# Where 31-tap convolution steps stand in VectorE's queue of an SSD scan

### What is the reference?

```
c = conf_a * sigmoid(conf_g)                       # 528 x 1024
c = depthwise_conv(c, w_conf_dw, b_conf_dw)        # 31 taps in each channel
c = silu(layer_norm(c, ...));  branch_conf = c @ w_conf_out
xbc = silu(depthwise_conv(xbc, w_ssm_conv, ...))   # 7 taps: xs, B, C
y = bidir_ssd(xs, dt, ..., B, C)                   # forward and backward chunked scan, 4 groups of 8 heads
y = rms_norm(y * silu(z));      branch_ssm = y @ w_ssm_out
h = h + (gates * branches) @ w_out;  h = h + expert_choice_ffn(rms_norm(h))
```

### What was edited?

The block of taps ahead of the state part goes away (14 in groups 0 to 2, 30 in group 3). Behind each of the four state updates stand 8 taps in groups 0 to 2 and 4 in group 3, where there were 6, 6, 6, 0 and 1, 1, 1, 0.

```diff
@@ -2049,7 +2049,6 @@
                     if g > 0 and t == 0:
                         gate_y(g - 1, NC - 1)
 
-                some_taps(14 if g < GROUPS - 1 else 30, 2 * g + 2)
                 for s, c in enumerate(range(NC - 1, 0, -1)):
                     t0, n = CHUNKS[c]
                     got(dve, ("sb", g, c))
@@ -2065,7 +2064,7 @@
                         ins = V_.tensor_tensor(dst, dst, PS[:, 6, :], ADD)
                     free(ins, ("sb", g, c))
                     dve.wait_ge(*freed(("sb", g, c)))
-                    some_taps((6 if g < GROUPS - 1 else 1) * (s < 3), 2 * g + 2)
+                    some_taps(8 if g < GROUPS - 1 else 4, 2 * g + 2)
                 for c, (t0, n) in enumerate(CHUNKS):
                     i = NC * g + c
                     F = FR[i % 2]
```

### What did one profiled run look like?

One profiled execution on the slowest core, in us unless ns is written; L12 is line 12 of the kernel. 1 busy time (PEld: TensorE's weight loads), 2 busy tenths in 40 slices (PEclk: granted clock), 3 DMA queues, 4 the chain that ended last, 5 costly groups with the idle time before them and its releaser, 6 DMA issues.

```text
span 2657.1 us, 42593 instructions
## 1 busy us (share of the span) xinstructions
PE 2522.0 (95%) x18335; PEld 1570.9 (59%) x18335; DVE 1097.1 (41%) x1514; ACT 816.4 (31%) x1353; POOL 347.4 (13%) x415
## 2 busy tenths in 40 slices
PE   8998899999989999998979979999999999999996
PEld 6755468887779898988869963333333333333332
DVE  4335456654439898986485440111111111111111
ACT  3256544443344555553454330010000000000001
POOL 0024011121102212121430100000000000000000
PEclk9999999999989999999989999999999999999998
DMA  5100168877745454546522549999999999999993
GB/s 207 68 32 1 52 232 300 284 282 265 271 156 191 139 196 148 197 147 191 154 96 102 222 154 404 401 400 400 397 393 397 399 396 398 395 394 394 403 407 119
DMA packets 129718, 676.36 MB, mean 255 GB/s; under 512 B 19300, under 2 KB 52068, under 8 KB 100228
## 3 DMA queue, kind: packets, MB, share of 16 engines
q1 hardware_dynamic: 56624, 554.81, 53.6%
q0 software_dynamic: 25632, 88.49, 9.8%
q10 hardware_dynamic: 47284, 30.42, 4.2%
HBM read 618.55 MB, written 55.12 MB: 254 GB/s over the span
## 4 chain that ended last, share of the span: by engine, by line
PE 78%; DVE 8%; DMA 6%; ACT 3%; issue 2%; POOL 1%; ACTq 1%; POOLq 0%; DVEq 0%; SPq 0%
PE PS L1125 37%; PE PS L815 11%; PE PS L997 4%; DMA arena<-w_proj 3%; PE PS L761 3%; PE PS L757 3%; PE PS L758 3%; PE PS L1002 2%; DMA ring<-ssd_sums 2%; PE PS L661 1%; PE PS L608 1%; ACT ring L1498 1%; PE PS L609 1%; PE PS L612 1%; PE PS L732 1%
## 5 line engine op out<-in xcount | busy, mean ns | idle before, releaser
L1125 PE MATMUL PS<-expert_ring_low,U 128*32 128x512 f32 x4608 | 509.7, 594 | 0.9 <-DVE U L2257 0.9
L1125 PE MATMUL PS<-expert_ring_high,U 128*32 128x512 f32 x4608 | 504.8, 592 | 0.0
L815 PE MATMUL PS<-XH,RINGF 128*128 128x264 f32 x2304 | 395.2, 290 | 9.6 <-ACT ring L1454 8.4
L1125 PEld LDWEIGHTS PS<-expert_ring_high,U 128*32 128x32 f32 x4608 | 148.0, 110 | 336.9 <-issue 335.8
L1125 PEld LDWEIGHTS PS<-expert_ring_low,U 128*32 128x32 f32 x4608 | 146.3, 110 | 332.7 <-issue 331.6
L815 PEld LDWEIGHTS PS<-XH,RINGF 128*128 128x128 f32 x2304 | 327.2, 191 | 17.8 <-ACT ring L1454 8.6
L815 PE MATMUL PS<-UH,RINGF 128*128 128x264 f32 x1152 | 236.1, 288 | 0.0
L2269 DVE TENSOR_TENSOR H<-H,PS 128x512 f32<-128x512 f32 x32 | 22.0, 688 | 440.0 <-PE PS L1125 424.5
L1989 DVE SCALAR_TENSOR_TENSOR H<-arena,par,H 128x528 f32<-128x528 f32 x240 | 187.5, 824 | 1.3
L815 PEld LDWEIGHTS PS<-UH,RINGF 128*128 128x128 f32 x1152 | 182.1, 192 | 0.0
L1685 ACT ACTIVATE H<-PS 128x512 f32<-128x512 f32 x32 | 19.1, 597 | 457.8 <-PE PS L1125 457.8
(11 more groups left out here) (348 smaller groups left out, 3680.6 us busy)
## 6 DMA issues: line engine op xcount, KB each, us to landing
expert_ring_low<-w_experts SPq DMA_DIRECT2D x96, 2048.0 KB, 11.6
expert_ring_high<-w_experts SPq DMA_DIRECT2D x96, 2048.0 KB, 11.2
arena<-w_proj POOLq DMA_DIRECT2D x72, 512.0 KB, 5.4
projection_low_parts<-PREL POOLq DMA_DIRECT2D x72, 512.0 KB, 4.2
ring<-w_proj SPq DMA_DIRECT2D x72, 512.0 KB, 3.7
RINGF<-projection_low_parts SPq DMA_DIRECT2D x72, 512.0 KB, 4.7
ring<-w_gu SPq DMA_DIRECT2D x11, 2048.0 KB, 9.8
ring<-ssd_sums ACTq DMA_DIRECT2D x32, 512.0 KB, 8.8
```

The source lines that it names most:

```text
L815: last = nc.tensor.matmul(PS[:, banks[i], 0:HT], w[:, k, :], x[:, k, lo:hi], start=start, stop=stop)
L1125: mm = nc.tensor.matmul(PS[QUAD * t:QUAD * t + QUAD, bank, :], stat(t), move(t), start=start, stop=stop)
```

### What were the times without the change?

| what | us |
|---|---|
| median of three runs | 2647.83 |
| the profiled execution, its own time | 2658.84 |
| span in the profile | 2657.1 |
| PE busy | 2522.0 (95%) |
| DVE busy | 1097.1 (41%) |
| ACT busy | 816.4 (31%) |
| POOL busy | 347.4 (13%) |

### What happened to the run time?

The edit cost 1.5% of the run time.

The changed kernel takes 2687.23 us, the median of five runs (2683.64 to 2690.50). The kernel before took 2646.45 us beside it (five runs, 2645.51 to 2658.84). The ratio is 1.0151, with an interval of 1.0134 to 1.0169: 40 us slower, between 35.5 and 44.7. The forecast was 33.3 us more, and 2681 us. The changed kernel's profiled execution took 2688.29 us, its span is 2686.5 us, and the mean granted clock 0.971, against 0.974.

What follows compares the result with a forecast made beforehand. PE was taken as the bound through groups 0 to 2, with DVE having little room. Groups 21.3 + group 3 4.0 + tail 8.0 = 33.3 us more, 2681 us; range for 8 in 10: 2665 to 2697 us.

Steps and rivals of the forecast that it cites:

- The block brings nothing by going: Ahead of the copy: removing the 14 or 30 taps starts no copy earlier, except by what POOL gains.
- the gain of 2.5 us from POOL: Group 0: POOL's first two products, freed of the taps, bring 2.5 of 3.2 us, so M1 ends 7.4 us later.
- M1 and its slack: Group 1, chunk 0: M1 ends 9.1 us later; slack is 1.5 us on the loads' side, 2.6 us on PE's.
- The whole chain behind the loads moves by that: Groups 0 to 2: loads, POOL's mask, XD, L2093 and PE's L968 all move by 6.1, 7.6 and 7.6 us.
- rival (b): Groups: loads land sooner, each group moves 2 us less, 15.3 us for three; 2668 us in all; chance 0.14.
- I count none: Groups, PE's new waits at L962: 2.0 us of lost clock each time fits into the wait at L968.
- rival (a): Groups: the lower clock behind PE's new waits costs 2.0 us four times, +8 us, 2689 us; chance 0.17.
- 21.3: Groups 0 to 2: sum of the chain's lateness, 6.1 + 7.6 + 7.6 us, with nothing caught up in the convolution part.
- Group 3: Four taps behind the last update make M1 later by 4.0 us, from 2.7 to 5; the other added taps are hidden.
- The tail: 17 more taps: first L2022 12.0 us later, new PE wait of 6.0 us, clock loss 2.0 us; 8.0 us in all.
- Rival (c): Groups: DVE's idle 6.5 us behind M1 takes up the taps; no slower, about 2646 us; chance 0.07.
- The chance of 0.89 for slower: Whole kernel: chance that the measured time is above 2661 us, slower by more than some 0.5%, 13 us.

Runs made afterwards that it cites:

- with the clock held up: Changed kernel with 7 unread matmuls of 512 columns added on PE ahead of its wait for M1 in chunk 0 of each group: 1.0094, +24.9 us.
- the groups alone: Kernel before with the change in groups 0 to 2 only, group 3 and the tail as before: 1.0109, +28.9 us.

### Why was the prediction right, and where its steps failed?

**The block brings nothing by going: right.** DVE's wait ahead of the copy grew to 12.52 us (about 13 was said), POOL's first products took 2.04 us, and the copy of group 0 came 0.76 us sooner by the distance from L815. In group 0 M1 ended 8.0 us later by that distance, where 7.4 was said: the gain of 2.5 us from POOL was put somewhat too high.

**M1 and its slack: right in size.** M1 of group 1 ends 8.75 us later (9.1 was said), and the loads leave 7.26 us later (7.6): the slack on that side was the 1.5 us that was read from the earlier trace rows. PE's new wait is 6.06 us (6.5).

**"The whole chain behind the loads moves by that": failed.** It moved by 4.4 us at POOL's mask in group 1, because the loads took 7.7 us in place of 10.6. In groups 0 to 2 they took 9.9 to 11.1 us in both profiles of the kernel before and 7.6 to 8.3 us in both of the changed kernel. That is the mechanism of rival (b), which named 2 us, and with the clock held up its price of 15.3 us for the three groups is near what was measured, 15.8 (17.5 without the wait for the gate sums). The prediction had taken for a constant a duration that went with what else the DMA engines carried: from issue to mask they moved 219 to 240 GB/s before and 128 to 139 GB/s in the changed kernel, where the two loads of 512 KB were nearly all of it. No run changed that traffic by itself.

**"I count none" of the clock in the groups: failed.** This is the mechanism of rival (a), and it was undersized as well. The argument was that 2.0 us of lost clock would fit into the wait at L968. But that wait rested on the late POOL. With POOL's chain ahead, PE was itself the late one: the wait at L968 is gone, and L2092 waits for PE's L957. And what is lost is not 2.0 us but 4.4 in the first profile (3.0 in the second, by 0.50 for five us and 0.91 for six). The 2.0 us had been read off behind a longer wait, after which PE started at 1235.69 us. The windows of the kernel before on both sides of the earlier trace rows are:

```profile
1229.50:1235.60 6.10, 0.00 (x0) 0.00 (x0) 6.10 (x10) 0.61 (x1) 0.00 (x0) 0.50 0.42 155
1239.70:1245.00 5.30, 5.30 (x46) 5.30 (x45) 0.00 (x0) 1.68 (x3) 3.54 (x4) 1.00 0.15 17
```

There the clock was at 0.50 from 1229.5 to 1239.7 us, and 6.2 of these 10.2 us fell into the wait, where they cost nothing. In group 1 of the changed kernel it was at 0.50 from 1009.7 to 1019.9 us, as long, but only 1.7 us of it fell into the shorter wait. The shorter wait left more of the low stretch to PE's work: 5.5 to 8.5 us in groups 0 to 2 of the two profiles, which costs half of that, 2.7 to 4.3 us. The Trainium skill, page "TensorE: Matmul & The Clock Gate", section "HAM oscillation — how this bites in real kernels", has matmuls behind each wait for data start at the lower clock. The waits of 5 to 6 us here agree (3.67 us for sixteen matmuls); behind waits of 1.8 to 2.0 us two of three did not (2.00 us).

The two failures have opposite signs, about 21.3 - 15.8 = 5.5 us too much and 9.6 us too little, so that 21.3 stands against 25.4 us (without the wait for the gate sums 3.8, 9.4 and 26.9). That the sum came near the result was in part luck: for the groups its account was wrong at two places that offset each other.

**Group 3: right**, 3.8 us at M1 against 4.0. **The tail: right in its own term**: the first L2022 ended 43.7 us behind the last L1971 in place of 31.8, 11.9 later (12.0 was said), the fourth output tile came 6.1 us later (6.0) behind a wait of 7.62 us, and the clock behind it was 0.65 for five us:

```profile
1426.00:1431.00 5.00, 5.00 (x28) 5.00 (x29) 3.37 (x4) 0.00 (x0) 0.00 (x0) 0.65 0.01 3
```

That is 5 x 0.35 = 1.75 us (2.0). Missing from the sum are the 2.8 us that group 3 lost between its chunks and the tail in the first profile, where the clock came back later behind unchanged waits.

So 33.3 + 4.1 (groups) + 2.8 (tail's start) - 0.4 (group 3 and tail, slightly lower than said) is 39.8 us, against 40.8 measured. It closes better than its terms are known, since single profiles of one kernel differ by 2 to 6 us over these stretches.

**Rival (c)** is excluded: the groups alone cost 28.9 us, and DVE still stood still for 64 - 58.70 = 5.3 us in the second stretch, where it had been 6.5: its idle time took up little of the taps. The chance of 0.89 for slower stood on the one thing that the runs bore out at every dose, that nothing hides a tap between the copy and M1.

### What carries over to other kernels?

Filler work on an engine that is idle 59% of the time is free only in particular waits. Before moving it, find the instruction behind it that another engine or a load waits for, and count slack there and not in busy time. And where a move makes the bounding engine wait for several us, add what its clock loses behind the wait, measured to the point where the clock is back at 1.00; a slack that absorbs it must not hang on the very chain that the move shifts.

### What was not expected of the hardware?

- Giving TensorE seven matmuls (14 records, 6.17 us) that nobody reads, in a wait of 6.06 us, made the changed kernel 14.6 us faster (four such places).
- With unchanged work and unchanged waits (6.6 and 2.7 us), the granted clock returned to 1.00 some 7 us earlier or later: 0.50, 0.50, 0.87, 1.00 in one kernel and 0.50, 0.50, 0.50, 0.61 in the other. What decides this was not found out.
- The clock was at 0.50 for 10.2 us around a wait of 8.37 us and, as long, around one of 6.06 us (6.8 us in that one's second profile). The shorter wait cost PE more work, since less of the low stretch fell into it.
- The same two loads of 512 KB took 7.6 to 8.3 us in groups 0 to 2 of the changed kernel, and 9.9 to 11.1 us in the kernel before, from issue to the mask that waits for them.
- POOL's first two products took 2.04 us with DVE still, and 2.3 to 6.9 us beside 14 to 18 taps.
